# A diffusion step with a mixture of experts: the last expert pair in PSUM banks of its own, and an attention copy moved behind the first tanh

**Profiler page.** The page is one execution under the profiler, slowest core; times in us unless marked ns, Lnnn a source line. Parts: engine busy times, 40 slices in busy tenths (PEclk is TensorE's granted clock), DMA queues, the critical chain, the costliest instruction groups (busy, mean ns, idle before and its releaser), DMA issues.

```text
span 632.1 us, 9020 instructions
## 1 busy us (share of the span) xinstructions
PE 589.6 (93%) x3400; PEld 415.7 (66%) x3400; DVE 307.2 (49%) x609; ACT 226.6 (36%) x429; POOL 39.7 (6%) x74
## 2 busy tenths in 40 slices
PE   2869999979999999999999989999999999999982
PEld 0567888877899899989999865344434543453321
DVE  1273368985776576546574482324323423333213
ACT  4272333212755463533343241413233332324113
POOL 1000006000000000000011120100020002000101
PEclk9969999979999999999999998999999999999986
DMA  8996888877915800916104864989999999999950
GB/s 322 394 337 222 275 313 293 312 232 201 85 2 149 195 2 18 314 34 225 78 34 171 328 269 166 351 318 371 407 418 413 413 415 418 414 411 415 416 208 29
DMA packets 93903, 164.16 MB, mean 260 GB/s; under 512 B 19340, under 2 KB 59680, under 8 KB 93864
## 3 DMA queue, kind: packets, MB, share of 16 engines
q1 hardware_dynamic: 82200, 160.92, 69.5%
q10 hardware_dynamic: 10512, 1.15, 4.7%
q0 software_dynamic: 1152, 1.58, 0.7%
HBM read 161.49 MB, written 4.75 MB: 263 GB/s over the span
## 4 chain that ended last, share of the span: by engine, by line
PE 63%; issue 25%; DMA 5%; DVE 3%; ACT 2%; POOL 2%; SPq 0%; ACTq 0%; POOLq 0%; DVEq 0%
PE ps L1655 14%; PE ps L1656 13%; PE ps L1657 13%; PE ps L2146 6%; PE ps L2171 4%; PE ps L1693 3%; DMA y_sample<-hg,rows 2%; DMA raw<-w_mod 1%; DMA x_tok<-x_sample 1%; PE ps L1773 1%; PE ps L1791 1%; PE ps L1761 1%; PE ps L1725 1%; PE ps L2124 1%; ACT ps L781 1%
## 5 line engine op out<-in xcount | busy, mean ns | idle before, releaser
L1655 PE MATMUL ps<-h_hi,w_hi 128*128 128x384 f32 x288 | 100.8, 350 | 0.7 <-DVE stats L1300 0.4
L1657 PE MATMUL ps<-h_hi,w_lo 128*128 128x384 f32 x288 | 97.3, 338 | 0.0
L1656 PE MATMUL ps<-h_lo,w_hi 128*128 128x384 f32 x288 | 97.3, 338 | 0.0
L545 DVE TENSOR_TENSOR w_lo<-raw,w_hi 128x1024 fp32r<-128x1024 f32 (+1 forms) x66 | 72.3, 1110 | 23.7 <-ACT w_hi L535 23.0
L2146 PE MATMUL ps<-raw,xp 128*64 128x512 f32 x320 | 72.1, 597 | 0.0
L535 ACT ACTIVATE w_hi<-raw 128x1024 fp32r<-128x1024 f32 (+1 forms) x66 | 61.5, 947 | 22.9 <-DMA raw<-w_in 19.4
L1655 PEld LDWEIGHTS ps<-h_hi,w_hi 128*128 128x128 f32 x288 | 54.1, 188 | 7.2 <-issue 5.6
L1656 PEld LDWEIGHTS ps<-h_lo,w_hi 128*128 128x128 f32 x288 | 54.1, 188 | 0.6 <-issue 0.5
L1657 PEld LDWEIGHTS ps<-h_hi,w_lo 128*128 128x128 f32 x288 | 54.1, 188 | 0.0
L2146 PEld LDWEIGHTS ps<-raw,xp 128*64 128x64 f32 x320 | 21.7, 137 | 40.4 <-issue 40.3
L1233 DVE SCALAR_TENSOR_TENSOR acc<-zpad,taps,acc 128x399 f32<-128x399 f32 x60 | 37.8, 695 | 0.0
(11 more groups left out here) (397 smaller groups left out, 1062.9 us busy)
## 6 DMA issues: line engine op xcount, KB each, us to landing
raw<-w SPq DMA_DIRECT2D x80, 512.0 KB, 9.9
raw<-w_mod SPq DMA_DIRECT2D x24, 1024.0 KB, 7.1
raw_m<-w SPq DMA_DIRECT2D x16, 1024.0 KB, 11.8
raw<-w_in SPq DMA_DIRECT2D x28, 512.0 KB, 6.9
raw_o<-w SPq DMA_DIRECT2D x16, 512.0 KB, 11.8
raw<-w SPq DMA_DIRECT2D x8, 1024.0 KB, 17.5
raw<-w_in SPq DMA_DIRECT2D x7, 1024.0 KB, 9.0
raw<-w_out SPq DMA_DIRECT2D x4, 1024.0 KB, 6.4
```

The lines of the kernel that those rows point to most:

```text
L545: eng.tensor_tensor(cut_chunk(w_lo, kind, i % SPLIT), raw_chunk(kind, s % RING, part), cut_chunk(w_hi, kind, i % SPLIT).bitcast(F32), ALU. ...
L1655: pe.matmul(out, a_hi, b_hi, start=start, stop=False)
L1656: pe.matmul(out, a_hi, b_lo, start=False, stop=False)
L1657: return pe.matmul(out, a_lo, b_hi, start=False, stop=stop)
```

**Timings so far.**

| what | before |
|---|---|
| median of 3 runs | 633.25 us |
| profiled execution, its own time / span | 633.81 / 632.1 us |
| TensorE busy | 589.6 us (93%) |
| VectorE / ScalarE busy | 307.2 / 226.6 us |
| weight stream, 500 to 600 us | DMA share 1.03, 415 GB/s |
| granted clock of TensorE, 605 to 610 / 610 to 613.5 / 613.5 to 618 / 618 to 621 us | 1.00 / 0.78 / 0.80 / 1.00 |
| `down(2)` / `down(3)`, 16 matmuls each | 3.65 / 4.55 us |
| half of `y_hi` (ScalarE) / half of `y_lo` (VectorE) | 0.60 / 0.69 us |
| scatter of pair 1: start of its first matmul to end of its share of the chain | 600.26 to 601.19 us |

**Computes.**

```python
merged = g[:, :, 0] * oa + g[:, :, 1] * of + g[:, :, 2] * oc      # g = sigmoid(ug), oa = attended @ w_attn_o
x = x + mod[:, 2] * (merged @ w_out)
h2 = rms_norm(x, norm2_g) * (1 + mod[:, 4]) + mod[:, 3]
x = x + mod[:, 5] * hier_moe(h2, ...)   # top-1 of 4 groups, top-2 of its 8 experts

hid = silu(einsum('nd,edf->nef', hf, w1)) * einsum('nd,edf->nef', hf, w3)
hid = hid * comb[:, :, None]
out = einsum('nef,efd->nd', hid, w2)
y = rms_norm(x, final_g)
```

**Patch.** ScalarE copies the last attended pair behind the tanh of the first gate chunk, where it was copied in front of the tanh of the second. In the last group, the gate rows are made in banks 0 and 1 once hdT of the last pair has been copied, and are copied to `hg` ahead of the last y; `down(3)` writes banks 6 and 7 and runs ahead of `scatter_step(2)`; both halves of the last y are split behind that scatter. Of the matmuls without a use that stood behind the last down product (`dense`), one is left of four. The counts in the branch for overfull experts follow.

```diff
 ScalarE, gate chunks
-                if d == 1:
-                    attended(PAIRS - 1)
...
                 act.activation(th[:, d % 2, :], ps[:, 3 + d % 2, 0:N], ACT.Tanh, scale=0.5).then_inc(gate_tanh, 1)
+                if d == 0:
+                    attended(PAIRS - 1)
 ScalarE, y_high of the last pair
+                        act.wait_ge(y_last, 1)
+                        act.activation(hg[:], ps[:, 0:2, :].rearrange("p a n -> p (a n)"), ACT.Copy).then_inc(y_hi_last, 1)
                         act.wait_ge(scattered, it * STEPS + p + 1)
-                        act.wait_ge(y_last, 1)
-                        act.activation(y_hi[:, 0:512], ps[:, 2, :], ACT.Copy).then_inc(y_hi_last, 1)
+                        act.wait_ge(y_last, 2)
+                        act.activation(y_hi[:, 0:512], ps[:, 6, :], ACT.Copy).then_inc(y_hi_last, 1)
                         act.wait_ge(m_done, freed(it, "C", 2 * p + 1))
-                        act.activation(y_hi[:, 512:D], ps[:, 3, :], ACT.Copy).then_inc(y_hi_ready, 1)
+                        act.activation(y_hi[:, 512:D], ps[:, 7, :], ACT.Copy).then_inc(y_hi_ready, 1)
 ScalarE, behind the groups
-            act.wait_ge(y_last, 2)
-            act.activation(hg[:], ps[:, 0:2, :].rearrange("p a n -> p (a n)"), ACT.Copy).then_inc(y_hi_last, 1)
 TensorE, down
-                            ins = pe.matmul(ps[rows, 2 + half, :], hdT[:, a, rows], moe_slot(BUF[s + e2])[:, w],
+                            ins = pe.matmul(ps[rows, (6 if split else 2) + half, :], hdT[:, a, rows], moe_slot(BUF[s + e2])[:, w],
 TensorE, end of a group
-                scatter_step(2)
-                down(3)
+                if last:
+                    pe.wait_ge(hd_ready, it * STEPS + STEPS)
+                    pe.wait_ge(cw_ready, it + 1)
+                    pe.wait_ge(sel_eT_ready, it + 1)
+                    gate_rows(0).then_inc(y_last, 1)
+                    down(3)
+                    scatter_step(2)
+                else:
+                    scatter_step(2)
+                    down(3)
 TensorE, behind the groups
-            dense(4, 1)
-            gate_rows(0).then_inc(y_last, 1)
+            dense(1, 2)
             pe.wait_ge(y_fin, 1)
```

More of the change, by code:

```diff
@@ L1087, in again, with after @@
                     xp_copy(nx, k)
-            rounds(act, item, again)
-            act.wait_ge(y_last, 2)
-            act.activation(hg[:], ps[:, 0:2, :].rearrange("p a n -> p (a n)"), ACT.Copy).then_inc(y_hi_last, 1)
+            def after(nx):
+                act.wait_ge(gate_done, nx + 1)
+                act.activation(hg[:], ps[:, 0:2, :].rearrange("p a n -> p (a n)"), ACT.Copy).then_inc(gate_out, 1)
+            rounds(act, item, again, after)
             link(act.activation(stats[:, 0, 7:8], eps_t[:, 0:1], ACT.Sqrt))
@@ L1569, in y_low @@
                     if last and p == STEPS - 1:
-                        dve.wait_ge(y_hi_last, 1)
-                        dve.tensor_tensor(y_lo[:, 0:512], ps[:, 2, :], y_hi[:, 0:512].bitcast(F32), ALU.subtract)
+                        dve.wait_ge(y_hi_last, 2)
+                        dve.tensor_tensor(y_lo[:, 0:512], ps[:, 6, :], y_hi[:, 0:512].bitcast(F32), ALU.subtract)
                         dve.wait_ge(y_hi_ready, it * STEPS + p + 1)
-                        dve.tensor_tensor(y_lo[:, 512:D], ps[:, 3, :], y_hi[:, 512:D].bitcast(F32), ALU.subtract).then_inc(y_ready, 1)
+                        dve.tensor_tensor(y_lo[:, 512:D], ps[:, 7, :], y_hi[:, 512:D].bitcast(F32), ALU.subtract).then_inc(y_ready, 1)
                         return
@@ L1629, in again, with after @@
                     xp_copy(nx, k)
-            rounds(dve, item, again)
+            def after(nx):
+                dve.wait_ge(gate_out, nx + 1)
+            rounds(dve, item, again, after)
             dve.tensor_copy(stats[:, 1, 7:8], eps_t[:]).then_inc(y_fin, 1)
@@ L2239, in again @@
             def again(nx):
+                pe.wait_ge(y_ready, nx * STEPS + 1)
                 pe.wait_ge(cw_ready, nx)
@@ L2253, in after @@
                 pe.wait_ge(xp_odd, (nx + 1) * (KT // 2))
+                gate_rows(0).then_inc(gate_done, 1)
             rounds(pe, item, again, after)
-            dense(4, 1)
-            gate_rows(0).then_inc(y_last, 1)
+            dense(1, 2)
             pe.wait_ge(y_fin, 1)
```

**Effect.** New time over old: 0.996, so close to no change.

The changed kernel takes 630.08 us (median of 20 runs, 628.75 to 634.01); the kernel before, timed beside it, 632.85 us. The ratio is 0.996, with an interval of 0.9947 to 0.9972: 2.5 us less, between 1.8 and 3.4 us.

A forecast was written before the change was run, and what follows sets the result against it. The prediction took TensorE to bound the kernel almost everywhere, with the weight stream also keeping the DMA engines full in the expert stage. 633.25 - 0.9 (copy) - 1.45 (end) = 630.9 us, range 629.4 to 632.8.

The forecast's parts named there:

- The wait at 272 us: Attended chunk: TensorE waits 1.22 us for the last pair's copy; copied behind the first tanh, worth about 1.2 us.
- How much of it reaches the end: Early copy: of about 1.2 us, 0.9 counted, as the expert weight stream must move ahead by as much.
- The caution: Expert stage: the 0.81 us wait for a weight slot at 605.59 shows the weight stream close to setting the time.
- The new order of the end: Last group: gate rows and last down product fill the 2.10 us wait; last scatter near 618.3 against 619.75, gain 1.45.
- taking the lower clock of the old end as a fixed cost: Old end: clock 0.78 to 0.80 after 2.10 us idle; after only 1 us it should stay up, down taking 3.65.
- The terms that the prediction names: End: down ends near 615.0, scatter 0.93, first high part 0.6, low parts twice 0.69, small copy; last scatter near 618.3.
- The cancelling pair at the very end: Last scatter: another 2 us gap may slow four matmuls; gate rows already copied let the first half multiply sooner; taken to cancel.

**Why the prediction was right, and which terms were off.**

The forecast was 630.9 us, 2.35 us below the 633.25 us it started from; measured were 630.08 us, and 2.5 us less than the old kernel beside it. The main cause is two gains in TensorE's order of work, each of which is there by itself: the attended chunk starts 1.37 us sooner after the last value product, and the stretch from the third down product of the last group to the end takes 24.55 us for 26.51. With the attention copy moved alone the kernel took 630.72 us against 632.19 (ratio 0.9978, 1.4 us less, interval 0.4 to 2.4), in another comparison 629.45 against 632.83 (0.9949, 3.2 us less, 2.2 to 4.3). With the new end alone it took 631.25 against 632.83 (0.9981, 1.2 us less, 0.4 to 2.0). 1.4 and 1.2 add up to 2.6 for a measured 2.5; with 3.2 for the copy they would come to 4.4, so the shares of the two parts are known only roughly. The prediction counted 0.9 for the copy, too little, and 1.45 for the end, more than the 1.2 measured. That the sum came so near is partly luck.

- **The wait at 272 us: right, and slightly undersized.** TensorE waited there for the last attended pair, whose copy stood behind work of a later stage in ScalarE's queue; the prediction put the wait at 1.2 us. From the last value product to the first attended chunk TensorE takes 6.00 us in each of the four profiles with the early copy and 7.33 to 7.38 in the four without: 1.37 us. The weight split that moved back delayed nothing. That it does not help to fill this idle time as long as the wait stays is shown by the old kernel with six useless matmuls in the gap: 632.85 us against 632.19, ratio 1.0009.
- **How much of it reaches the end: counted at 0.9, measured at 1.4 or more.** The caution was that the weight stream of the experts is close to setting the time. It does take something back: from the first group's copy of `sel_eT` (the scatter's selection matrix) to the last group's third down product the four profiles with the early copy take 215.2 to 215.7 us, those without 214.2 to 215.3. The wait for weights ahead of that product was 1.42 or 1.43 us in six of the eight profiles, two of them without the early copy, and 0.81 and 0.66 in the other two. But the third down product itself comes earlier: 337.7 to 339.5 us after the last value product with the early copy, 339.4 to 340.4 without.
- **The new order of the end: right in its times.** The prediction said that gate rows and the last down product would fill the wait for y, the output, of the third expert pair, that the clock would stay up behind a gap of about 1 us, and that the split of the last y would lie open. The idle time is 1.07 us for 2.10, the clock 1.00, the last down product takes 3.65 us for 4.55. From the end of the third down product to the last scatter 9.05 us were forecast and 8.92 measured (607.40 to 616.32). The terms that the prediction names end at 618.1 us, 0.2 before the 618.3 it used.
- **The step that failed: taking the lower clock of the old end as a fixed cost.** The prediction read 0.78 to 0.80 behind the 2.10 us gap and counted its loss in full, to come to 1.45 us. Of the four profiles with the old end and its gap open, two have the lower clock (26.51 and 26.65 us from the third down product to the end) and two do not (25.25 and 25.07). The new end takes 24.51 and 24.55. So the order itself is worth 0.5 to 0.7 us where the clock stays up, and a further 1.3 to 1.6 us in those executions in which it would have fallen. The timed gain of the new end alone, 1.2 us (0.4 to 2.0), is a mean over both. How often the clock falls there is not settled. Four profiles are few, and 37 of 52 timed executions of the old kernel had a mean clock of 0.978 or more, as had the four profiles that lost the least clock, none of them at the end. From that I estimate that the fall is rarer than one in two, but only one of those four had the old end with its gap open.
- **What the order gains at full clock.** TensorE does not idle less in sum: 1.83 us of new idle time appear ahead of the last scatter. Against the old end at full clock (the kernel with the early copy alone, 25.25 us), 0.3 us are gained up to the last scatter and 0.4 behind it. In that old end the split of the last y was complete at 614.29 us, but the last scatter started at 614.94, behind four useless matmuls and the gate rows in TensorE's queue. The gate rows moved alone, into the gap, might have brought as much; no run shows it.
- **The cancelling pair at the very end: half wrong.** A second fall of the clock at the last scatter was allowed for, behind a new 2 us gap, against a gain from the gate rows being copied early. The gap came (1.83 us) and the fall did not: the clock is 1.00 from 614 to 617 us and 0.96 from 617 to 619, and falls only at 618.8, when the last scatter is done. What stayed is the gain: from the last scatter to the end 11.98 us, for 12.35 before. VectorE now waits for the scatter alone.

Open: with the early copy the clock falls at 367 to 373 us in three of four profiles, where TensorE waits for other engines anyway; in the fourth, and in all four without it, it falls at 380 to 387, in the first products of the experts. The early place saves 1.7 us (8.14 to 8.19 us for 9.79 to 9.87 from the expert totals to the copy of `sel_eT`). Whether the early copy brings this about, or it was chance over eight profiles, was not settled. It bears on how the copy gains. In the one profile with the early copy and a late fall, the third down product comes 339.51 us after the last value product, hardly earlier than the 339.41 to 340.44 without the copy; in the three with an early fall it comes after 337.73 to 337.95. So part of the gain may be the place of the fall and not the wait. That one timing of the early copy gave 3.2 us and the other 1.4 goes with the clock, too: all six executions of the first had a mean clock of 0.978 or more, eight of twelve of the second 0.977 or less, on another chip.

**What to carry to other kernels.**

A copy that waits in an in-order queue behind work of a later stage is worth moving when its input has been ready for long and another engine stands idle for it; the two distances to compare are the one from the producer to the copy (4.5 us here) and the one from the consumer's last work to its start (1.2 us). When work is put into a wait of TensorE, count the shorter wait, less what opens elsewhere (here 1.03 us less in one place and 1.83 us more in another), and count a lower clock only for the share of executions that show it. A stage table over several profiles, with the same events in each, tells a fixed gain (7.37 us to 6.00) from one that comes and goes (26.51 us or 25.25); one pair of profiles does not.

**What was not expected of the hardware.**

The same instructions with the same idle time end up at different clocks. Behind 2.09 to 2.10 us of idle time TensorE went on at 1.00 in two profiles. In the two others the clock fell to half, 0.1 and 1.6 us after TensorE had started again, and stayed there for 3.4 us, so that sixteen matmuls took 4.55 and 5.35 us for 3.65. Behind 1.07 us it did not fall in either of two profiles, and behind 2.21 us with the new order it did not fall in one. The Trainium skill, page "TensorE: Matmul & The Clock Gate", section "What's actually happening", says that the window of the clock's activity monitor is free-running and does not reset when a kernel starts. One and the same kernel, with 25.25 us for its end in one profile and 26.65 in another, agrees with that; no run here shows the monitor itself.

In the last group the step from the second half of the last up product to the third down product takes 5.08 us in the kernel after (598.67 to 603.75, 3.65 us of matmuls and 1.42 us of waiting) and 4.47 in the one before (601.12 to 605.59). The weight stream ran at 414 to 416 GB/s through 450 to 600 us in all eight profiles, and two weight slots of 1,024 KB at 414 GB/s are 5.07 us. The two numbers meet, so at that place the stream, and not TensorE, appears to set the step.
